# Search steps kept out from between a group's dots and its weights, and the final sum at its own chunk's end

### Which function is being tuned?

```python
def chunk(xc):                      # 128 tokens
    q = (xc @ wq).reshape(PEER_CHUNK, PEER_HEADS, PEER_DK).astype(jnp.float32)
    s1 = jnp.einsum('thd,hnd->thn', q[..., :D_HALF], keys[0].astype(jnp.float32))
    s2 = jnp.einsum('thd,hnd->thn', q[..., D_HALF:], keys[1].astype(jnp.float32))
    v1, i1 = lax.top_k(s1, PEER_TOPK)
    v2, i2 = lax.top_k(s2, PEER_TOPK)
    ...
    best, pos = lax.top_k(cand, PEER_TOPK)
    idx = jnp.take_along_axis(cand_idx, pos, axis=-1)
    g = jax.nn.softmax(best, axis=-1)
    u = u_tab[idx]
    act = jax.nn.gelu(jnp.einsum('td,thkd->thk', xc, u))
    w = g.astype(xc.dtype) * act
    return jnp.einsum('thk,thkd->td', w, v_tab[idx])
...
    x = x + mixed @ w_out[layer]
    xn = rmsnorm(x, ffn_norm_g[layer])
    x = x + peer(xn, peer_wq[layer], peer_keys[layer], peer_u[layer], peer_v[layer])
return rmsnorm(x, final_norm_g)
```

### What does the change do?

A front step whose vector-engine phases add up to more than 2.0 in the cost table is no longer placed behind part 1 of a group, that is between its dots and its weights; it and the steps behind it wait for part 2. And `final_sum` of chunks 0 to 4, which stood behind the first half of the next chunk's first dots, now stands directly at the end of its own chunk; for chunks 5 to 7 its place stays.

```diff
+LONG_STEP = 2.0
...
+    def dve_time(step):
+        return sum(COST.get(name, 0.0) for eng, name, *_ in step if eng == "dve")
+
...
                     out.append(("group", c, g, part))
-                    if c > 0 and g == 0 and part == 0:
-                        out.append(("front", "dve", "final_sum", c - 1))
                     if c == 0:
                         for step in own.pop((g, part), []):
                             out += phases(step)
                     goal = total[busy] * (done + 0.01) / ((b - a) * SLOTS * PARTS - ahead)
                     while nxt[busy] < len(steps[busy]) and spent[busy] < goal:
+                        if part == 1 and dve_time(steps[busy][nxt[busy]]) > LONG_STEP:
+                            break
                         spent[busy] += weight(busy, steps[busy][nxt[busy]])
                         out += phases(steps[busy][nxt[busy]])
                         nxt[busy] += 1
...
-        if c + 1 == CHUNKS or not any(a <= c + 1 < b for a, b in span.values()):
-            out.append(("front", "dve", "final_sum", c))
+        out.append(("front", "dve", "final_sum", c))
```

### What does the profiler show before the change?

One profiled execution on the slowest core, in us unless ns is written; L12 is line 12 of the kernel. 1 busy time (PEld: TensorE's weight loads), 2 busy tenths in 40 slices (PEclk: granted clock), 3 DMA queues, 4 the chain that ended last, 5 costly groups with the idle time before them and its releaser, 6 DMA issues.

```text
span 3128.0 us, 28254 instructions
## 1 busy us (share of the span) xinstructions
PE 2358.0 (75%) x7390; PEld 1249.7 (40%) x7390; DVE 2516.5 (80%) x5568; ACT 971.1 (31%) x2206; POOL 1338.1 (43%) x1152
## 2 busy tenths in 40 slices
PE   8688886798888896777878888677687755555555
PEld 7566463355544453224544433344233211111111
DVE  1588879789998699887778788789977788888887
ACT  2134411312665211333127646312122211112112
POOL 0133323334343233343343343433344477757774
PEclk9899998899999897898989889899789877777777
DMA  6899899899897998999999989999999999999998
GB/s 249 313 370 380 326 411 357 338 400 401 339 355 307 374 387 329 378 390 412 419 420 397 360 354 410 418 420 393 375 420 418 421 422 422 422 421 422 422 422 349
DMA packets 181430, 1199.65 MB, mean 384 GB/s; under 512 B 20272, under 2 KB 20272, under 8 KB 49840
## 3 DMA queue, kind: packets, MB, share of 16 engines
q0 software_dynamic: 147456, 1073.81, 84.9%
q1 hardware_dynamic: 33840, 124.29, 10.2%
HBM read 1189.63 MB, written 8.39 MB: 383 GB/s over the span
## 4 chain that ended last, share of the span: by engine, by line
DMA 29%; DVE 28%; PE 24%; ACT 11%; issue 6%; POOL 2%; POOLq 0%; DVEq 0%; ACTq 0%; SPq 0%
DMA ring<-in_uv,idx 16%; DVE ring L1192 12%; DMA ring<-in_uv,cur_idx 11%; PE vacc L1013 9%; DVE acc L1212 6%; PE bank L1055 5%; ACT L821 4%; PE bank L1123 3%; PE o_ps L1017 1%; ACT diag L846 1%; ACT g_ge L842 1%; POOL ring L804 1%; DMA x_scratch<-xb 1%; DVE lt L1345 1%; DVE g_w L1201 1%
## 5 line engine op out<-in xcount | busy, mean ns | idle before, releaser
L1013 PE MATMUL vacc<-ring,diag 128*128 128x512 f32 x1866 | 1167.2, 752 | 711.1 <-ACT diag L846 710.7
L804 POOL DMA_INDIRECT ring<-in_uv,idx x800 | 929.2, 1162 | 1608.4 <-PE vacc L1013 906.8
L1192 DVE CUSTOM_DVE_ANT_0 ring<-ring,xn 128x1024 f32<-128x1024 f32 x1024 | 1230.2, 1221 | 222.2 <-DMA ring<-in_uv,idx 175.9
L1013 PEld LDWEIGHTS vacc<-ring,diag 128*128 128x128 f32 x1866 | 390.5, 226 | 1350.3 <-ACT diag L846 1010.9
L1212 DVE SCALAR_TENSOR_TENSOR acc<-ring,g_w,acc 128x512 f32<-128x512 f32 (+1 forms) x854 | 690.3, 808 | 40.7 <-DVE g_w L1201 0.5
L842 ACT ACTIVATE g_ge<-dots 128x2 f32<-128x2 f32 (+1 forms) x448 | 91.2, 204 | 1649.2 <-DVE dots L1192 1641.9
L846 ACT ACTIVATE diag<-ident,g_w 128x128 f32<-128x128 f32 x933 | 320.9, 393 | 191.9 <-DVE g_w L1201 187.6
L804 POOL DMA_INDIRECT ring<-in_uv,cur_idx x224 | 285.8, 1276 | 145.4 <-POOL cur_idx L793 82.0
L1055 PE MATMUL bank<-hT,wpool 128*128 128x256 f32 (+2 forms) x1280 | 288.1, 383 | 1.6 <-DVE hT L1249 1.6
L1055 PEld LDWEIGHTS bank<-hT,wpool 128*128 128x128 f32 x1280 | 221.2, 193 | 77.9 <-issue 21.6
L821 ACT ACT_TABLE_LOAD x187 | 239.9, 1283 | 4.1 <-PEq L1506 0.8
(11 more groups left out here) (145 smaller groups left out, 1682.9 us busy)
## 6 DMA issues: line engine op xcount, KB each, us to landing
wpool<-in_w_in SPq DMA_DIRECT2D x96, 512.0 KB
wpool<-in_peer_wq SPq DMA_DIRECT2D x64, 512.0 KB
wpool<-in_w_out SPq DMA_DIRECT2D x32, 512.0 KB
ring<-in_uv,idx POOLq DMA_INDIRECT x800
xb<-in_x SPq DMA_DIRECT2D x13, 512.0 KB
x_scratch<-xb SPq DMA_DIRECT2D x8, 512.0 KB, 10.0
acc<-x_scratch SPq DMA_DIRECT2D x8, 512.0 KB, 10.5
out<-acc SPq DMA_DIRECT2D x8, 512.0 KB
```

Source lines behind the costliest of these rows:

```text
L804: nc.gpsimd.indirect_dma_start(ring[:, s, :], None, uv, bass.IndirectOffsetOnAxis(ap=row, axis=0))\
L1013: ins = nc.tensor.matmul(vacc[:, :], diag[:, q * group_of(c) + s, :], ring[:, q * group_of(c) + s, D:D + PE_COLS], start=first and s == 0, ...
L1192: ins = nc.vector.tensor_tensor_reduce(out=ring[:, s, 0:D], in0=ring[:, s, 0:D], in1=xn[:, c % 2, :], scale=1.0, scalar=0.0, op0=ALU.mult, ...
```

### How long did it take before?

| | |
|---|---|
| median of 3 runs | 3129.77 us (3129.04 to 3142.33) |
| profiled execution | 3129.77 us, span 3128.0 us |
| vector engine busy | 2516.5 us, 80% |
| TensorE busy | 2358.0 us, 75% |
| scalar engine busy | 971.1 us, 31% |
| GpSimd busy | 1338.1 us, 43% |
| moved by DMA | 1199.65 MB, mean 384 GB/s |
| chain that ended last | DMA 29%, DVE 28%, PE 24%, ACT 11%, issue 6% |

### What did the forecast say?

In the search stages the vector engine or the gather DMA was taken as the limit. Earlier slots -8, lost GELU cover +5 and final sums +3 us summed to 0: 3129 us, within 3105 to 3147 us.

### Faster or slower?

Slower: a run takes 0.62% more time than it did.

The change made the kernel slower: 3153.55 us (median of 8, 3149.39 to 3157.78) against 3130.73 us (median of 8, 3129.04 to 3142.56) for the kernel before; ratio 1.0062, 95% interval 1.0047 to 1.0079, that is some 19 us by the ratio (15 to 25) and 22.8 us between the two medians. The profiled execution took 3157.92 us, with a span of 3156.2 us: the slow end of its runs, while the profiled execution of before, 3129.77 us, stood at the fast end of its own. So the 28.2 us between the two spans hold more than the change.

A forecast was written before the change was run, and what follows sets the result against it.

The forecast's parts named there:

- ring slots that free earlier: Where the DMA lacked slots, above all chunk 0's groups of four: weights no longer held back by a search step, -8 us.
- lost cover of the GELU: Half of 72 covering groups lose it, 36 x 0.44 = +16 us idle, perhaps a third where the vector engine limits: +5 us.
- earlier final sums: Five final sums ahead of 1.2 to 2.4 us of dots wait longer for TensorE's last products: +3 us if half counts.
- a ceiling: Some 39 us of gather waits in the three search stretches looked at (11.4 + 10.8 + 16.7), above the -8 us.
- 36 groups were estimated: Half of the 72 groups (448 - 376) that hid the GELU latency were taken to lose that cover.
- only a third of it: Of +16 us idle from lost GELU cover, perhaps a third lies where the vector engine is the limit: +5 us.
- the mean of all, 0.44 us: Vector engine's mean wait for the GELU, 165.3 / 376, used as the price of each group that loses its cover.
- the 1.3 us that I had set as the most: Upper bound on each of five final sums' longer wait for TensorE's last products; +3 us if half of it counts.
- The other possibility that I named: Every lost GELU cover and final-sum wait counts instead: about 3148 us; chance of a slower kernel 0.20.

The follow-up runs named there:

- the cover given back: Against the kernel before: long steps held back as in the rule, but a short first piece stays between dots and weights; final_sum unmoved; 3135.14 us, ratio 1.0011.

### Why was the prediction wrong?

The forecast was no measurable change: 3129 us (3105 to 3147), as a sum of -8 us from ring slots that free earlier, +5 us from lost cover of the GELU and +3 us from earlier final sums. The kernel took 3153.55 us against 3130.73 us, ratio 1.0062 (1.0047 to 1.0079).

**The main cause.** A front step that stands between a group's last dot product and its weights is work that the vector engine does while the scalar engine computes the GELU. The change takes the long steps out of that place. In 31 of the 448 groups nothing is left there (6 in chunk 0, 4 in chunk 1, 12 in chunk 2, 2 in chunk 4 and 7 in chunk 5), and the vector engine waits at the weights instead: 408 such waits against 376, 179.9 us against 165.3 us. In chunk 2 and early in chunk 5 each key-list step that is moved away sets the engine back by 0.36 us, of which 0.27 us are the wait itself. At that price for all of them, an estimate, 31 x 0.36 = 11 us; with the rule for long steps alone the kernel took 1.0030 of before (1.0015 to 1.0045), some 10 us. With the same rule, but a first piece of each held step (0.69 us of MAX8, say) left in front of the weights, the waits were back at 379 and the ratio at 1.0011 (0.9996 to 1.0026). The two intervals overlap; what tells the kernels apart is the stretch of chunk 2 in which the vector engine is the limit: 351.5 to 352.7 us in the four kernels that keep the cover or nearly all of it (before, the final sums moved alone, only the vector engine's part of a long step left in place, and a first piece left in place), 357.2 to 359.2 us in the four that do not (the change, the rule for long steps alone, the same from chunk 2 on, and only the vector engine's part held back). From the last weights before a moved step on, those four lose 4.3 to 4.4 us there, whatever else differs between them.

The price does not account for everything. With the rule kept out of chunks 0 and 1, 21 groups lose their cover, 8 us at 0.36 us each, and the kernel took 1.0043 of before (1.0031 to 1.0055), 10 to 17 us. What the rest is stays open, and the 0.36 us are not measured by themselves in chunks 0, 1 and 4.

**The step that failed first: the gain.** I expected -8 us because weights that are not held back by some 3.8 us let the ring slots free sooner. The 8 were chosen below a ceiling, not worked out. The weights did come sooner, and no time followed: even with a first piece of each held step left as cover, so that it waited for the GELU 379 times, the kernel took 1.0011 of before (0.9996 to 1.0026), where -8 us would be 0.9974. In chunk 2's stretch the waits for gathers fell by 3.6 us (10.8 to 7.2) while those for the GELU rose by 7.9 us (19.3 to 27.2), and the DMA share went from 0.96 to 0.95. The waits for gathers in the whole span did fall by 8.3 us (175.9 to 167.6), but they were 169.0 us too with only the final sums moved, so that is not the earlier slots. In chunk 0 the DMA share for the same work was 0.92 against 0.94 before. My reading, argued and not shown by a run of its own: a vector engine that is busy 308 of 353 us reads a gather later or earlier only as its own work allows, and slots that are free sooner were not what it was short of. I took the gather waits (38.9 us in three stretches) for a ceiling of what early slots can give, but had tied none of them to a long step in that place.

**The step that was mis-sized: how much of the lost cover counts.** The mechanism, its place and its count were right: 36 groups were estimated, 31 it was. But I let only a third of it count, +5 us, on the ground that most groups lie where the DMA is the limit; measured were some 10 us. The long steps are not spread over the kernel like the groups are. Most are search steps that come in dense runs: 12 of the 31 stand in chunk 2, where the vector engine was busy 308 of 353 us, and 5 more at the start of chunk 5. There the lost cover counted in full, 4.3 to 4.4 us in chunk 2. The size of one wait was off as well: I took the mean of all, 0.44 us, and found 0.27 us in ten of the twelve groups of chunk 2 and 2.6 us in the two that lost a look-up, where the scalar engine still loads its function table (1.28 us) as the dots end.

**The final sums.** +3 us was expected for sums that come before the next chunk's first dots and wait for TensorE's last products. With this move alone the kernel took 1.0016 of before (1.0004 to 1.0028), about 5 us. At the end of chunk 4 the vector engine now waits 2.73 us where it waited for nothing, above the 1.3 us that I had set as the most, without a row for it. Waits of this kind differ from trace to trace (0.94 us there in the changed kernel), so how the 5 us divide over the chunk ends is not settled.

With the three terms as they came, nothing, 10 and 5 us, the sum is some 15 us where I had 0; the gain that did not come makes 8 of them, the lost cover 5 and the sums 2. The two parts measured alone add to 0.46%, the whole to 0.62% (0.47 to 0.79); with some 0.15% of uncertainty on each this is no contradiction, and no third cause was found. The other possibility that I named, every lost cover and every wait for TensorE counting, came closest; I gave it 3148 us, but its own terms, 16 us and 5 x 1.3 us, add to 3152 us.

**What the two profiles do not show.** Between their spans lie 28.2 us, but 11.6 us of them had passed before the first instruction that the change moves. There the same 1715 matmuls in the same order took 341.1 us against 330.4 us, at a granted clock of 0.88 against 0.90, between the engine's two levels of 1.2 and 2.4 GHz. In the second half of chunk 1, 2.8 to 4.1 us came on top in the changed kernel and in four of the others (the final sum moved alone, the rule alone, the rule from chunk 2 on, the cover given back), with TensorE's busy time 3.5 to 8.8 us longer; two of these have there the order of before. A comparison of single traces is best made in stretches with the same clock.

The Trainium skill, Perfetto Trace Analysis, section Optimizing Scalar/DVE Operations, puts the fixed overhead of a scalar-engine operation on SBUF at about 93 ns, with a profiled latency of about twice that. The trace agrees: twice 93 ns is 186 ns, an estimate, and the GELU took 203 ns on two columns and 205 ns on four. So the width of a group hardly matters to it, groups of two and of four slots have the same usual wait, 0.27 us, and smaller groups only have more of them.

### What carries over to other kernels?

Before a step is moved out from between a producer on one engine and its consumer, ask whose latency it hides: a stretch of work there is a delay for what follows and a cover for what is awaited, and where its engine was the limit here only the cover counted. A short piece (here 0.69 us against a wait of 0.27 us) was enough as cover, and the long rest could go behind the weights. Count such losses not by the share of the span in which an engine is the limit, but by the places where the moved steps stand.

### What did the runs show beyond this?

- A wait of 0.27 us costs 0.36 us of the vector engine's time: from the start of the last dot's readout to that of the weights it is 0.35 us (1142.28 to 1142.63 us), while work that follows a readout without a wait starts at the readout's own time (1141.13 us in the trace of the changed kernel).
- Splitting a step across engines can cost more than moving it whole: with TensorE's part held back and the vector engine's not, the kernel took 1.0097 of before (1.0082 to 1.0111), by a new wait of the key lists for their scores (15.1 us in 5 waits in chunk 0). With only the vector engine's part held back it took 1.0058 (1.0044 to 1.0073).
- One execution of the kernel in which only the vector engine's part moves took 11610.64 us at a granted clock of 1.0. Its five others took 3147.48 to 3158.94 us, and no run here explains it.
